# Branch A's two products of the last 130 tokens in full fp32, from unsplit weight tiles

**Profile.** The page is one execution under the profiler, slowest core; times in us unless marked ns, Lnnn a source line. Parts: engine busy times, 40 slices in busy tenths (PEclk is TensorE's granted clock), DMA queues, the critical chain, the costliest instruction groups (busy, mean ns, idle before and its releaser), DMA issues.

```text
span 584.8 us, 9374 instructions; the slowest of 8 cores (583.5 to 584.8 us)
## 1 busy us (share of the span) xinstructions
PE 570.6 (98%) x3700; PEld 497.9 (85%) x3700; DVE 467.4 (80%) x746; ACT 336.0 (57%) x425; POOL 30.8 (5%) x60
## 2 busy tenths in 40 slices
PE   8899999999999999999999999999899999999995
PEld 5899899999999999989988987887649987888884
DVE  3877697794994985939939987999877779999994
ACT  4878344634443534246244266879556668877774
POOL 2131100100100100100101010000000000000000
PEclk9999999999999999999999999999999999999998
DMA  8943546814703823326426779999999959999940
GB/s 227 322 101 104 171 145 163 254 61 128 243 21 113 262 61 99 120 72 184 144 73 182 222 221 329 315 343 330 326 315 324 328 168 330 333 339 318 330 167 36
DMA packets 34573, 121.64 MB, mean 208 GB/s; under 512 B 4753, under 2 KB 4913, under 8 KB 34514
## 3 DMA queue, kind: packets, MB, share of 16 engines
q1 hardware_dynamic: 32256, 116.93, 62.9%
q0 software_dynamic: 2128, 3.96, 2.4%
q10 hardware_dynamic: 146, 0.16, 0.1%
HBM read 120.36 MB, written 0.66 MB: 207 GB/s over the span
## 4 chain that ended last, share of the span: by engine, by line
PE 88%; DVE 6%; ACT 3%; issue 1%; DMA 1%; DVEq 0%; ACTq 0%
PE ps L455 26%; PE ps L711 19%; PE ps L422 16%; PE ps L439 7%; PE ps L514 5%; PE ps L436 4%; DVE w_lo L400 2%; PE ps L833 2%; PE ps L814 2%; PE ps L969 2%; PE ps L730 1%; DMA xin<-x 1%; ACT prob L499 1%; DVE xn L510 1%; PE ps L816 1%
## 5 line engine op out<-in xcount | busy, mean ns | idle before, releaser
L400 DVE TENSOR_TENSOR w_lo<-w_raw,w_hi 128x1024 fp32r<-128x1024 f32 x116 | 138.2, 1219 | 14.7 <-ACT w_hi L393 14.5
L393 ACT ACTIVATE w_hi<-w_raw 128x1024 fp32r<-128x1024 f32 (+1 forms) x117 | 119.5, 1050 | 24.8 <-PE ps L439 16.4
L711 PE MATMUL ps<-w_hi,h_b 128*128 128x256 f32 x384 | 69.8, 282 | 0.0
L439 PE MATMUL ps<-h_b,w_hi 128*128 128x260 f32 (+1 forms) x256 | 62.3, 320 | 0.0
L711 PEld LDWEIGHTS ps<-w_hi,h_b 128*128 128x128 f32 x384 | 59.5, 189 | 0.0
L455 PE MATMUL ps<-w_hi,n_t 128*128 128x512 f32 x176 | 57.7, 399 | 0.0
L711 PE MATMUL ps<-w_lo,h_b 128*128 128x256 f32 x192 | 53.9, 281 | 0.0
L524 DVE TENSOR_TENSOR kk<-ps,kk 128x1024 fp32r<-128x1024 f32 x8 | 9.7, 1219 | 45.8 <-ACT kk L521 45.8
L711 PE MATMUL ps<-w_hi,h_a 128*128 128x256 f32 x256 | 46.3, 282 | 0.0
L436 PE MATMUL ps<-h_b,w_lo 128*128 128x130 f32 (+1 forms) x256 | 43.8, 252 | 0.0
L422 PE MATMUL ps<-h_a,w_hi 128*128 128x512 f32 (+1 forms) x144 | 41.7, 374 | 0.8 <-ACT prob L1112 0.8
(11 more groups left out here) (252 smaller groups left out, 1267.5 us busy)
## 6 DMA issues: line engine op xcount, KB each, us to landing
w_raw<-wt SPq DMA_DIRECT2D x121, 512.0 KB, 6.5
raw_mid<-wt SPq DMA_DIRECT2D x36, 512.0 KB, 10.1
raw_more<-wt SPq DMA_DIRECT2D x28, 512.0 KB, 12.2
raw_early<-wt SPq DMA_DIRECT2D x13, 512.0 KB, 9.7
xin<-x SPq DMA_DIRECT2D x8, 512.0 KB, 12.0
raw_late<-wt SPq DMA_DIRECT2D x7, 512.0 KB, 10.5
raw_last<-wt SPq DMA_DIRECT2D x6, 512.0 KB, 10.4
row<-rows POOLq DMA_DIRECT2D x3, 512.0 KB, 9.3
```

What stands on the lines that cost most here:

```text
L393: act.activation(hi, source, ACT.Copy).then_inc(w_hi_done, 1)
L400: eng.tensor_tensor(lo, source, hi.bitcast(F32), ALU.subtract).then_inc(w_lo_p if by_pool(n) else w_lo_v, 1)
L439: last = pe.matmul(both, w[HI][:, block], moving(kd), start=(kd == 0), stop=(kd == KD - 1))
L711: last = pe.matmul(o, x(kd)[a], both_tiles(n, b, kd), start=(kd == 0 and a == b), stop=(kd == KD - 1 and a == LO))
```

**Starting point.**

- time, median of 3: 586.52 us
- profiled execution: time, span of its slowest core: 586.6 us, 584.8 us
- TensorE matmul busy: 570.6 us (98%)
- TensorE weight load busy: 497.9 us (85%)
- VectorE busy: 467.4 us (80%)
- ScalarE busy: 336.0 us (57%)
- mean DMA rate: 208 GB/s
- granted TensorE clock by core: 0.996 to 0.999
- time on the chain of waits, TensorE's share: 88%

**Computes.**

```python
def hybrid_mixer(h, w_in, ...):
    z = jnp.einsum("btd,de->bte", h, w_in)      # 1024 tokens x 1024 -> 12 parts
    (a_b, a_c, a_u, q, k, v, f_logit, c_val, c_gate, g_a, g_b, g_c) = split_columns(z)
    y_a = a_b * causal_depthwise_conv(a_c * a_u, conv_a)        # branch A, width 3
    y_a = jnp.einsum("btc,cd->btd", y_a, w_out_a)
    ...                                          # branch B: forgetting attention, 16 heads
    u = c_val * jax.nn.sigmoid(c_gate)           # branch C: convolution of width 31
    ...
    merged = ga * y_a + gb * y_b + gc * y_c
    return jnp.einsum("btd,de->bte", merged, w_o)
```

**Modification.** The two tiles of branch A of each of the eight channel blocks (`a_c` and `a_u`, 16 tiles) are no longer split. TensorE multiplies the raw fp32 tile with an fp32 copy of the core's last 130 tokens (`own_f`, written once by ScalarE from PSUM near the start). VectorE's two-part sums of these products become one copy and one multiplication. The raw tiles are held until their product is done; a sixth raw slot (`raw_room`, in space that was reserved and unused) is open from the first branch A tile to the gates. The ring gives each load the open slot that is free first, where before it gave the one whose last tile came first. The places in the split ring are counted by split tiles alone.

```diff
 TILE_AT = []
+WHOLE = []
...
     n = len(TILE_AT)
-    for e in (2 * g + 1, 2 * g) if n % SPLIT == SPLIT - 1 else (2 * g, 2 * g + 1):
+    for e in (2 * g + 1, 2 * g) if (n - len(WHOLE)) % SPLIT == SPLIT - 1 else (2 * g, 2 * g + 1):
         use(at_pair(e, kind))
...
+def use_branch_a(b):
+    T_A.append(use(at_pair(b, A_C), 2))
+    WHOLE.extend((T_A[-1], T_A[-1] + 1))
+
+
 def use_branch(b):
     T_C.append(use(at_pair(b, C_VAL), 2))
-    T_A.append(use(at_pair(b, A_C), 2))
+    use_branch_a(b)
...
 T_K, T_F, T_V = [use(at_pair(0, KEY))], use(W_FORGET), [use_group(0, VALUE)]
 T_Q, T_B, T_C, T_A = [use_group(0, QUERY)], [], [], []
-T_A.append(use(at_pair(0, A_C), 2))
+use_branch_a(0)
 T_C.append(use(at_pair(0, C_VAL), 2))
...
 R_MIX, R_GATE_B, R_GATE_C, R_GATE_A, R_MEM, R_X, R_FF, R_OUT = range(8)
-R_ALWAYS, R_EARLY, R_MID, R_MORE, R_LATE, R_LAST = range(6)
-N_MID, N_MORE, N_MEM_T, N_LATE = T_GC, T_OB + 18, T_O + 4, T_FF + 14
+R_ALWAYS, R_EARLY, R_MID, R_MORE, R_LATE, R_LAST, R_ROOM = range(7)
+N_MID, N_MORE, N_MEM_T, N_LATE, N_ROOM = T_GC, T_OB + 18, T_O + 4, T_FF + 14, T_A[0]
 RAW_ROOMS = ((R_ALWAYS, 0, RAW, 0, T_USES), (R_EARLY, RAW, 4, N_MID, N_MEM_T), (R_MID, RAW + 4, 4, N_MID, T_USES),
-             (R_MORE, RAW + 8, 4, N_MORE, T_USES), (R_LATE, RAW, 2, N_LATE, T_USES), (R_LAST, RAW + 2, 2, N_LATE, T_USES))
-RAW_SLOTS = RAW + 12
+             (R_MORE, RAW + 8, 4, N_MORE, T_USES), (R_LATE, RAW, 2, N_LATE, T_USES), (R_LAST, RAW + 2, 2, N_LATE, T_USES),
+             (R_ROOM, RAW + 12, 1, N_ROOM, T_GB))
+RAW_SLOTS = RAW + 13
...
 def whole(n):
-    return T_O <= n < T_O + KD
+    return n in WHOLE or T_O <= n < T_O + KD
...
 SPLIT_TILES = [n for n in range(T_USES) if not whole(n)]
 SPLIT_INDEX = {n: i for i, n in enumerate(SPLIT_TILES)}
+
+
+def released(n):
+
+    if whole(n):
+        return n
+    i = SPLIT_INDEX[n] - SPLIT
+    return SPLIT_TILES[i] if i >= 0 else i
...
         open_now = {s0 + i: (room, i) for room, s0, count, start, end in RAW_ROOMS if start <= n < end
                     for i in range(count)}
-        i = min(open_now, key=lambda s: (last.get(s, -1), s))
+        i = min(open_now, key=lambda s: (released(last[s]) if s in last else -SPLIT - 1, s))
         slots.append(i)
...
             xn = sb("xn", [P, 2, D], scope=s3)
         with ExitStack() as s0:
-            sb("kk_room", [P, TB // 2, 2 * P], scope=s0)
+            raw_room = sb("raw_room", [P, 1, T], scope=s0)
             kk = sb("kk", [P, 2, T], R32, scope=s0)
...
             res = sb("res", [P, D], scope=s2)
             raw_more = sb("raw_more", [P, 4, T], scope=s2)
+            sb("below_y", [P, 16], scope=s2)
             with ExitStack() as s4:
...
         kb = sb("kb", [P, T], R32)
         vals = sb("vals", [P, 3, TB, P])
-        sb("room", [P, T])
+        own_f = sb("own_f", [P, KD, NA_TOK])
         pt = sb("pt", [P, TB, 2 * P])
...
         c_rows = nc.dram_tensor("c_rows", (NH, 2, T), F32, kind="Internal").ap()
         rooms = {R_ALWAYS: w_raw, R_EARLY: raw_early, R_MID: raw_mid, R_MORE: raw_more,
-                 R_LATE: raw_late, R_LAST: raw_last}
+                 R_LATE: raw_late, R_LAST: raw_last, R_ROOM: raw_room}
         u_flat = u_acc[:, :, :].rearrange("p k t -> p (k t)")
...
         g_added, g_sig, m_part, m_done, m_trans, m_hi = sems(
             "g_added", "g_sig", "m_part", "m_done", "m_trans", "m_hi")
-        ac_ready, au_summed, au_ready, a_step, b_rows, y_ready, y_hi, y_lo = sems(
-            "ac_ready", "au_summed", "au_ready", "a_step", "b_rows", "y_ready", "y_hi", "y_lo")
+        own_saved, ac_ready, au_ready, a_step, b_rows, y_ready, y_hi, y_lo = sems(
+            "own_saved", "ac_ready", "au_ready", "a_step", "b_rows", "y_ready", "y_hi", "y_lo")
         kx_hi, kx_lo, vx_hi, vx_lo, qx_ready, qx_hi, qx_lo, r_added = sems(
...
             if RAW_BEFORE[n] is not None:
                 sp.wait_ge(*raw_read(RAW_BEFORE[n]))
+            if n == N_ROOM:
+                sp.wait_ge(n_ready, TB)
             if n == N_MID:
...
         def split_hi(act, n):
             act.wait_ge(w_loaded[raw_slot(n)], 16 * RAW_USES[n])
-            if n >= SPLIT:
+            if SPLIT_INDEX[n] >= SPLIT:
                 act.wait_ge(gemm_done, SPLIT_TILES[SPLIT_INDEX[n] - SPLIT] + 1)
...
             def both_tiles(n, s, kd):
-                i, j = sorted((n % SPLIT, (n + 1) % SPLIT))
+                i, j = sorted((SPLIT_INDEX[n] % SPLIT, SPLIT_INDEX[n + 1] % SPLIT))
                 return (w_hi, w_lo)[s][:, i:j + 1:j - i, kd * P:(kd + 1) * P]
...
                     last_tokens(T_C[e] + i, o, NC_TOK)
+            def whole_tokens(n, o):
+                pe.wait_ge(w_loaded[raw_slot(n)], 16 * RAW_USES[n])
+                for kd in range(KD):
+                    last = pe.matmul(o[:, 0:NA_TOK], raw(n)[:, kd * P:(kd + 1) * P], own_f[:, kd, :],
+                                     start=(kd == 0), stop=(kd == KD - 1))
+                last.then_inc(gemm_done, 1)
+
             def branch_a(e):
                 if e:
                     pe.wait_ge(ac_ready, e)
-                last_tokens(T_A[e], bank(psum[2], 1), NA_TOK)
+                whole_tokens(T_A[e], bank(psum[2], 1))
                 if e:
-                    pe.wait_ge(au_summed, e)
-                last_tokens(T_A[e] + 1, bank(psum[2], 0), NA_TOK)
+                    pe.wait_ge(au_ready, e)
+                whole_tokens(T_A[e] + 1, bank(psum[2], 0))
...
                 pe.wait_ge(cg_ready, branches)
                 pe.wait_ge(ac_ready, branches)
-                pe.wait_ge(au_summed, branches)
+                pe.wait_ge(au_ready, branches)
                 for i in range(2):
...
             first_keys(3).then_inc(gemm_done, 2)
             values(0)
+            pe.wait_ge(own_saved, 2)
             own_rows(T_Q[0], psum[3][:, 0:GROUP_W])
...
             block_hi(7)
             splits.before(0)
+            act.wait_ge(n_lo, TB - 1)
+            act.activation(own_f[:, :, 0:HALO_A], by_block(psum[2])[:, :, P - HALO_A:P], ACT.Copy).then_inc(own_saved, 1)
+            act.wait_ge(n_lo, TB)
+            act.activation(own_f[:, :, HALO_A:], by_block(psum[3]), ACT.Copy).then_inc(own_saved, 1)
             act.wait_ge(const_done, 6)
...
             def branch_a_c(e):
                 v.wait_ge(gemm_done, T_A[e] + 1)
-                two_part_sum(v, a_c[:, :], psum[2][:, HALF:], NA_TOK, ac_ready)
+                v.tensor_copy(a_c[:, :], psum[2][:, HALF:HALF + NA_TOK]).then_inc(ac_ready, 1)
...
                 v.wait_ge(gemm_done, T_A[e] + 2)
-                two_part_sum(v, a_pad[:, :], bank(psum[2], 0), NA_TOK, au_summed)
-                v.wait_ge(au_summed, e + 1)
                 v.wait_ge(ac_ready, e + 1)
-                v.tensor_tensor(a_pad[:, :], a_pad[:, :], a_c[:, :], ALU.mult).then_inc(au_ready, 1)
+                v.tensor_tensor(a_pad[:, :], psum[2][:, 0:NA_TOK], a_c[:, :], ALU.mult).then_inc(au_ready, 1)
```

**Effect.** Run time went up by 1.1%.

The changed kernel takes 592.84 us against 586.35 us before; the ratio is 1.0109, with a 95% interval from 1.0094 to 1.0123. It is slower by 1.1%, where 584.4 us was forecast. (One of its four executions, with the cores of one die at a granted clock of 0.87 to 0.91, is left out of the ratio.)

What follows compares the result with a forecast made beforehand. TensorE was taken to bound the kernel where the change acts. 586.5 us less 2.2 us for 16 branch A tiles gave 584.3 us, plus 0.1 us for the joints: 584.4 us, range 583.3 to 586.3 us.

Steps and rivals of the forecast that it cites:

- The step that failed: Raw tiles held until TensorE has read them: the sixth slot pays for them, no new wait for a load expected.
- the 16 splits which go away: On ScalarE and VectorE, about 1.0 and 1.2 us each: they lie off the path.
- The way to the slower side: Held tiles make queued loads late; TensorE waits 0.5 us in six branch stretches: 587.4 us; slower by over 0.2%: 0.10.
- The gain that was forecast: TensorE's branch A tiles: from 1.87 to 1.73 us a tile, 0.14 us each, 2.2 us for 16 tiles.
- The term for ScalarE: Two token copies, estimated 1.3 us, fill its idle 1.33 us before the forget logits; forget chain may shift 0.1 us.

**Why the prediction was wrong.**

The main cause of the 1.1%: VectorE makes its splits of weight tiles in a fixed order among its short steps. With branch A's tiles out of the ring of six split places, the split that stands ahead of branch A's two short steps for channel block 3 became that of a tile ten places further on in the load order, where it had been six. The load of that tile is late, because four of the six raw slots are kept by unsplit tiles until TensorE has multiplied them. VectorE sat idle for this load and began the split at 157.1 us, and TensorE's scores, which need the short steps, waited with it: 4.6 us of idle TensorE on the slowest core, and then some 5 us of products at the low clock, 2.3 us more than the same products took before. With only these two short steps moved ahead of the splits, the kernel took 584.68 us where it had taken 592.84.

The step that failed. The prediction put the cost of held slots at nothing: "The sixth slot pays for the raw tiles that are now held", and no new wait for a load was expected. The runs show such a wait, through VectorE, of 4.6 us with what hangs on it. That the 16 splits which go away lie off the path was right. What was not asked is which splits stay and where they now stand: VectorE may still go six splits ahead of TensorE, but at this place six splits reach ten tiles ahead in the load order, and the six raw slots don't reach as far.

The way to the slower side. It was named as held slots and late loads, at 587.4 us, with TensorE waiting some 0.5 us in each of six stretches. The held slots and late loads were right: with one raw slot less (five) the kernel took 606.02 us, with one more (seven) 586.12. The rest was not. TensorE never waits for a load itself; one long wait through VectorE, and on some cores a second of up to 1.0 us, replaced six short ones; and the fall of the clock was left out. A 10% chance for "slower" was too low for a mechanism that was seen and not traced through the ring.

The ledger for core 0 shows how much each part is. The first score products of the third pair of heads, before and after the change:

```profile
155.12 0.97 PE L814 MATMUL ps<-kk,qq 64*128 64x512 f32 x6 [0.25 <-DVE a_pad L446]
```

```profile
159.06 1.65 PE L839 MATMUL ps<-kk,qq 64*128 64x512 f32 x6 [4.56 <-DVE a_pad L1538]
```

And the starts of the mask products that end the scores:

| scores of pair | before, us | after, us | difference, us |
|---|---|---|---|
| 1 | 66.92 | 67.00 | +0.1 |
| 3 | 157.16 | 162.77 | +5.6 |
| 4 | 199.68 | 205.82 | +6.1 |
| 5 | 236.44 | 243.53 | +7.1 |
| 8 | 355.70 | 362.52 | +6.8 |

From the first to the third, +5.5 us: 4.56 of wait in place of 0.25, 1.67 for the scores at the low clock (3.71 us from their start to the mask product in place of 2.04), less 6 tiles of 0.075 us, makes 4.31 + 1.67 - 0.45 = 5.5. The 0.5 us to the fourth is the rest of the products at the low clock, 0.6 us, less two tiles. A further 1.0 us is the second wait on `a_pad`, until 241.5 us.

The gain that was forecast. Its mechanism was right, its size was not: 2.2 us for 16 tiles was worked out from eight products of 128 columns that run at 0.106 us an instruction, and 130 columns were scaled to 0.108. Measured are 0.112 us an instruction (1.79 us a tile), so 0.075 us a tile and 1.2 us in all. Why two more columns cost 0.006 us and not 0.002 is not shown. With the wait out of the way, by the two short steps moved, this gain is there: from the first to the eighth scores core 0 needs 288.78 us before and 287.48 us in that form, so 1.3 us less, of which 14 tiles make 1.05 and the vanished wait on `a_pad` 0.25. The whole kernel gains 1.9 us in that form; of the remaining 0.6 us the two tiles of block 0 make 0.15, the rest is not assigned.

The term for ScalarE held: its two copies of the tokens took 0.17 and 1.03 us and fit into its idle time. Ahead of the forget logits core 0's ScalarE still waits for TensorE, 0.34 us where it had waited 1.33, and goes on at 39.26 us where it had at 39.03.

What stays open: why that late load takes 8.13, 7.93, 8.05 and 8.11 us on cores 0, 2, 4 and 7 but 5.89, 5.71, 5.66 and 5.60 us on cores 1, 3, 5 and 6. This is what parts the cores with long spans from the others (together with a slot that comes free somewhat later on some). The record shows where the time goes: it is the third of three loads issued within 0.85 us, and already the first of them takes 4.9 to 5.6 us on cores 0, 2, 4 and 7 and 3.3 to 3.6 us on the others. Windows from the issue of that first load, on core 0 and then on core 3 (window, its length, granted clock, DMA share, GB/s):

```profile
146.99:147.99 1.00, 1.00 0.09 37
147.99:148.99 1.00, 1.00 0.00 0
148.99:149.99 1.00, 1.00 0.56 143
```

```profile
144.15:145.15 1.00, 1.00 0.17 20
145.15:146.15 1.00, 1.00 0.78 225
146.15:147.15 1.00, 1.00 0.98 377
```

On core 0 nothing moves in the second microsecond, where core 3 has 225 GB/s. After three, core 0 is 442 KB behind, at 377 GB/s an estimated 1.2 us, half of the 2.4 us between their late loads. So a good part of the difference is a late start, and a lower rate while the data flow isn't all of it. What holds the start back, and whether the neighbouring core has to do with it, no run here tests.

**What to carry to other kernels.**

When tiles leave one of two chained rings, list for every remaining step which tile it now waits for, and follow that tile's load back through the slots; the busy shares that go down say nothing about it. In an in-order engine, put the short steps that another engine waits for ahead of the prefetch work whose result is needed much later, since prefetch can stall on a load. A wait of TensorE of some 4.5 us cost more than its length here, 1.7 us more by the products of the next scores alone, as they ran at the lower clock.

**What the runs showed of the hardware.**

A full fp32 product of 130 columns by a 128x128 tile is two TensorE instructions, 0.112 us each; the same work in fp32r, one instruction of 260 columns and one of 130, takes 0.117 us each. So on tiles this narrow the unsplit product cost less than the two instructions over the split parts.

With eight cores streaming the same weights, the third of three loads of 512 KB issued together fell into two groups, 5.6 to 5.9 us on four cores and 7.9 to 8.1 us on the other four, and part of the difference was a late start: on core 0 nothing moved in the second microsecond after the first issue. Which cores have the long loads changes: in the run with the two short steps moved, loads of 6.9 to 8.2 us stand on cores 1, 2 and 7. A ring that just holds on four cores can stall on the other four, so the list of cores has to be read before the page of the slowest one.
